# A two-layer mixer stack: first token units on unscaled input, and row sums behind the split

## The diff under test

The four token units now take gain times x, without the root, from a pair of tiles of six slices (`early`) that are written as each slice of the input lands; slices 6 and 7 reuse the places of 0 and 1 once the first unit is done. The root is put on at the eviction of their banks, as a scale per token (`token_rstd`). The sums over the features, per token column and spread over all partitions, run on TensorE after the first token unit. The normed slices are still made, for the units that follow, and the splits of units 1 to 3 move in between. Seven matmuls of the first high part into an unused bank stand ahead. In the feed-forward part the row sum of an entry follows the next unit's split instead of preceding it, the extra entries lie one unit later, and one more turn of VectorE's, ScalarE's and TensorE's loop is written out.

```diff
+EARLY = 6
...
+        def early_part(k):
+            if k >= EARLY:
+                act.wait_ge(K.unit_done.sem, K.unit_done.base + 1)
+            early_high.up(act.activation(early[0][:, k % EARLY, :], src[:, k, 0:S], ACT.Identity, scale=gain(k)))
+
         exp_and_log(act)
+        act.wait_ge(K.signals["gain_loaded"].sem, 16)
         for k in range(KD):
             if k % 2 == 0:
                 act.wait_ge(K.x_slice[k // 2].sem, 16)
+            if k < EARLY:
+                early_part(k)
             square.up(act.activation(t[:, k, :], src[:, k, 0:S], ACT.Square))
+        split_high(K, act, 0, 1)
         act.wait_ge(stat.sem, stat.base + 1)
-        link(act, K.act_step, act.activation(rstd, K.ps[0][:, :], ACT.Ln, bias=K.eps[:, 0:1], scale=1.0 / D))
+        link(act, K.act_step, act.activation(token_rstd, K.ps[5][:, 0:NT], ACT.Ln, bias=K.eps[:, 0:1], scale=1.0 / D))
+        token_ready.up(act.activation(token_rstd, token_rstd, ACT.Exp, scale=-0.5))
+        link(act, K.act_step, act.activation(rstd, K.ps[4][:, :], ACT.Ln, bias=K.eps[:, 0:1], scale=1.0 / D))
         rstd_ready.up(act.activation(rstd, rstd, ACT.Exp, scale=-0.5))
+        split_high(K, act, 0, 2)
+        for k in range(EARLY, KD):
+            early_part(k)
         for k in range(KD):
             act.wait_ge(scaled.sem, scaled.base + k + 1)
             high_ready.up(act.copy(dst[0][:, k, :], t[:, k, :]))
-            if k == 3:
-                split_high(K, act, 0, 1)
+            if k == 1:
+                split_high(K, act, 0, 3)
+
+    def sums(pe):
         pe.wait_ge(K.signals["loaded"].sem, K.signals["loaded"].n)
         pe.wait_ge(added.sem, added.base + 1)
-        stat.up(pe.matmul(K.ps[0][:, :], const(K, "ones"), rstd, start=True, stop=True))
+        for m in range(NT):
+            pe.matmul(K.ps[5][:, m:m + 1], rstd[:, m * P:m * P + P], const(K, "ones")[:, 0:1], start=True, stop=True)
+        stat.up(pe.matmul(K.ps[4][:, :], const(K, "ones"), rstd, start=True, stop=True))
 
     @K.block.vector
     def _(dve):
-        for k in range(1, KD):
+        def early_part(k):
+            dve.wait_ge(early_high.sem, early_high.base + k + 1)
+            early_low.up(dve.scalar_tensor_tensor(early[1][:, k % EARLY, :], src[:, k, 0:S], gain(k),
+                                                  early[0][:, k % EARLY, :].bitcast(F32), ALU.mult, ALU.subtract))
+
+        for k in range(KD):
+            if k < EARLY:
+                early_part(k)
+            if k == 0:
+                continue
             dve.wait_ge(square.sem, square.base + k + 1)
             ins = dve.tensor_tensor(rstd, t[:, 0, :] if k == 1 else rstd, t[:, k, :], ALU.add)
...
         added.up(ins)
+        split_low(K, dve, 0, 1)
+        dve.wait_ge(rstd_ready.sem, rstd_ready.base + 1)
+        split_low(K, dve, 0, 2)
+        for k in range(EARLY, KD):
+            early_part(k)
...
-                if k - 2 == 3:
-                    split_low(K, dve, 0, 1)
+            if k == 3:
+                split_low(K, dve, 0, 3)
...
+    @K.block.tensor
+    def _(pe):
+        pe.wait_ge(K.high_split.sem, 1)
+        for _ in range(7):
+            pe.matmul(K.ps[7][:, :], K.w_high[:, 0, 0:P], K.w_high[:, 0, 0:S], start=True, stop=True)
...
                     if m == 0:
-                        pe.wait_ge(norm_low.sem, norm_low.base + kt + 1)
-                    mm = three_products(pe, K.ps[m][:, :], tuple(x[:, kt, m * P:m * P + P] for x in h),
+                        pe.wait_ge(early_low.sem, early_low.base + kt + 1)
+                    mm = three_products(pe, K.ps[m][:, :], tuple(x[:, kt % EARLY, m * P:m * P + P] for x in early),
...
+            if j == 0:
+                sums(pe)
 
         for j in range(N_STEADY):
             for kt in range(KD):
+                if j == 0:
+                    pe.wait_ge(norm_low.sem, norm_low.base + kt + 1)
                 k_step(j, kt)
...
+        act.wait_ge(token_ready.sem, token_ready.base + 1)
...
-            tile_out.up(act.copy(v[:, m, :], K.ps[m][:, :]))
+            tile_out.up(act.activation(v[:, m, :], K.ps[m][:, :], ACT.Identity, scale=token_rstd[:, m:m + 1]))
...
-UP_MODS = range(RING, 9 * RING)
+UP_MODS = range(RING + 1, 9 * RING + 1)
...
-            K.entries, K.loop_first = entries(2 * KF, UP_MODS), 1
-        loops = ((1, 9), (9, 10)) if c_rows is not None else None
+            K.entries, K.loop_first = entries(2 * KF, UP_MODS), 2
+        loops = ((1, 2), (2, 9), (9, 10)) if c_rows is not None else None
...
-                if c_rows is not None and not isinstance(i, int):
-                    modulate(K, dve, rows_up, i, j, ds(i * RING + (j - RING), 1), mod_streams[0])
...
                 if not (opening and j == 1):
                     split_low(K, dve, i, j + 1)
+                if c_rows is not None and (not isinstance(i, int) or i == 1):
+                    column = slice(j, j + 1) if isinstance(i, int) else ds(i * RING + (j - RING), 1)
+                    modulate(K, dve, rows_up, i, j + 1, column, mod_streams[0])
                 convolve(i, j)
...
-                for a, b, streams in ((1, 5, (1, 0)), (5, 9, (0,))):
+                for a in (0, 1):
+                    for j in range(RING):
+                        unit(a, j)
+                for a, b, streams in ((2, 5, (1, 0)), (5, 9, (0,))):
...
+            gain = prm(K, "norm_g", 0, KD)
+            K.signals["gain_loaded"].up(act.dma_start(gain, dram["parameters"][:, 0:KD]), 16)
...
-            for dst, src in ((K.cst[:, :], dram["constants"]), (K.prm[:, :], dram["parameters"])):
+            for dst, src in ((K.cst[:, :], dram["constants"]), (K.prm[:, KD:], dram["parameters"][:, KD:])):
```

More of the change, by code:

```diff
@@ L282, in _, with first_norm @@
             sp.dma_start(K.ring[:, u % RING], K.w_units[u]).then_inc(K.slot_full[u % RING].sem, 16)
-def first_norm(K, src, dst, t, rstd, gain):
+EARLY = 6
+def first_norm(K, src, dst, t, rstd, gain, early, token_rstd):
     square, added, stat, rstd_ready, scaled, high_ready, low_ready = (K.signals[n] for n in (
         "square", "added", "stat", "rstd", "normed", "high_ready", "low_ready"))
+    early_high, early_low, token_ready = (K.signals[n] for n in ("early_high", "early_low", "token_rstd"))
     @K.block.scalar
     def _(act):
+        def early_part(k):
+            if k >= EARLY:
+                act.wait_ge(K.unit_done.sem, K.unit_done.base + 1)
+            early_high.up(act.activation(early[0][:, k % EARLY, :], src[:, k, 0:S], ACT.Identity, scale=gain(k)))
         exp_and_log(act)
+        act.wait_ge(K.signals["gain_loaded"].sem, 16)
         for k in range(KD):
@@ L310, in _ @@
             high_ready.up(act.copy(dst[0][:, k, :], t[:, k, :]))
-            if k == 3:
-                split_high(K, act, 0, 1)
-    @K.block.tensor
-    def _(pe):
+            if k == 1:
+                split_high(K, act, 0, 3)
+    def sums(pe):
         pe.wait_ge(K.signals["loaded"].sem, K.signals["loaded"].n)
         pe.wait_ge(added.sem, added.base + 1)
-        stat.up(pe.matmul(K.ps[0][:, :], const(K, "ones"), rstd, start=True, stop=True))
+        for m in range(NT):
+            pe.matmul(K.ps[5][:, m:m + 1], rstd[:, m * P:m * P + P], const(K, "ones")[:, 0:1], start=True, stop=True)
+        stat.up(pe.matmul(K.ps[4][:, :], const(K, "ones"), rstd, start=True, stop=True))
     @K.block.vector
     def _(dve):
-        for k in range(1, KD):
+        def early_part(k):
[7 more added lines that the diff above has]
+                continue
             dve.wait_ge(square.sem, square.base + k + 1)
@@ L327, in _ @@
         added.up(ins)
+        split_low(K, dve, 0, 1)
[3 more added lines that the diff above has]
+            early_part(k)
         dve.wait_ge(K.signals["loaded"].sem, K.signals["loaded"].n)
-        dve.wait_ge(rstd_ready.sem, rstd_ready.base + 1)
         for k in range(KD + 2):
@@ L336, in _ @@
                                                ALU.subtract))
-                if k - 2 == 3:
-                    split_low(K, dve, 0, 1)
+            if k == 3:
+                split_low(K, dve, 0, 3)
+    return sums
 def finish_norm(K, src, dst, parts, t, rstd, extra=None, warm=0, free=None):
@@ L1256, in stick_breaking_attention, with recur_and_project @@
     K.unit_used.n += 1
-def recur_and_project(K, pairs, p, v, h, scratch, small):
+def recur_and_project(K, pairs, p, v, h, scratch, small, early, sums, token_rstd):
     sig = K.signals
@@ L1352, in first_low @@
                           ALU.subtract).then_inc(K.unit_used.sem, 1)
-    norm_low = sig["low_ready"]
+    norm_low, early_low, token_ready = sig["low_ready"], sig["early_low"], sig["token_rstd"]
     normed_x = norm_low.base + KD
@@ L1768, in split_next @@
                 first_low(dve, N1T + j + 2)
-        for n in range(2, N1T + 1):
+        for n in range(4, N1T + 1):
             first_low(dve, n)
@@ L2798, in _ @@
                 dve.wait_ge(rows_ready.sem, rows_ready.n)
-                for j in range(RING):
```

(15 more changed lines are left out.)

## What the kernel has to compute

```python
def rms_norm(x, g):
    x32 = x.astype(jnp.float32)
    y = x32 * lax.rsqrt(jnp.mean(x32 * x32, axis=-1, keepdims=True) + RMS_EPS)
    return (y * g.astype(jnp.float32)).astype(x.dtype)
...
        h = rms_norm(x, norm_g[l])
        p = h @ w_in[l]
        (fq, fk, fv, fg, ff, sq, sk, sv, sg, rw, rg, lx, lg) = split_columns(p)
```

## The kernel as it stood

| What | Value |
|---|---|
| Median of 3 runs | 2099.38 us |
| Profiled execution, own time | 2091.42 us |
| Span of its profile | 2089.2 us |
| TensorE matmul, busy | 2022.1 us (97%), 11458 matmuls |
| VectorE, busy | 1290.9 us (62%) |
| ScalarE, busy | 733.6 us (35%) |
| Mean granted TensorE clock | 0.989 |

### Profiler output for the unedited kernel

How to read it: one execution, slowest core, us unless ns; L and a number is a source line. 1 busy time by engine, 2 the same in 40 slices (tenths; PEclk the granted TensorE clock), 3 DMA queues, 4 the chain that set the end, 5 groups by cost and what they waited for, 6 DMA issues and landing times.

```text
span 2089.2 us, 29950 instructions
## 1 busy us (share of the span) xinstructions
PE 2022.1 (97%) x11458; PEld 1641.1 (79%) x11458; DVE 1290.9 (62%) x2083; ACT 733.6 (35%) x1178; POOL 84.1 (4%) x156
## 2 busy tenths in 40 slices
PE   6999999999999899999999999999999999999999
PEld 4777776577788678788888888887787777888887
DVE  4764424657458684688877665546477747666644
ACT  4521112744346452411111122234365432222332
POOL 0001000000030000000000000000220000000000
PEclk9989998999999999999999999999999999999999
DMA  5212125522362301233443333332543022232232
GB/s 191 71 61 92 63 97 184 192 91 86 133 180 66 127 1 52 90 102 121 130 130 120 101 101 123 99 111 89 157 138 127 1 91 81 90 100 92 99 101 81
DMA packets 57523, 217.40 MB, mean 104 GB/s; under 512 B 7296, under 2 KB 7296, under 8 KB 56272
## 3 DMA queue, kind: packets, MB, share of 16 engines
q1 hardware_dynamic: 46752, 168.32, 24.5%
q0 software_dynamic: 9296, 44.86, 6.6%
q10 hardware_dynamic: 1376, 2.85, 0.4%
HBM read 200.78 MB, written 15.20 MB: 103 GB/s over the span
## 4 chain that ended last, share of the span: by engine, by line
PE 86%; DVE 8%; ACT 3%; issue 3%; DVEq 0%; ACTq 0%
PE psum L225 22%; PE psum L226 22%; PE psum L227 22%; PE psum L777 3%; PE psum L551 2%; PE psum L738 2%; PE psum L765 2%; PE psum L1474 1%; PE psum L1969 1%; PE psum L2097 1%; PE psum L233 1%; PE psum L554 1%; PE psum L2503 1%; PE psum L1500 1%; DVE neg_max L809 1%
## 5 line engine op out<-in xcount | busy, mean ns | idle before, releaser
L225 PE MATMUL psum<-h_high,unit_high 128*128 128x512 f32 (+1 forms) x1704 | 622.0, 365 | 7.6 <-DVE unit_low L454 4.3
L226 PE MATMUL psum<-h_low,unit_high 128*128 128x512 f32 (+1 forms) x1704 | 612.3, 359 | 0.0
L227 PE MATMUL psum<-h_high,unit_low 128*128 128x512 f32 (+1 forms) x1704 | 611.5, 359 | 0.0
L446 ACT CAST unit_high<-ring 128x1024 fp32r<-128x1024 f32 x194 | 203.4, 1049 | 574.9 <-PE psum L227 568.5
L225 PEld LDWEIGHTS psum<-h_high,unit_high 128*128 128x128 f32 x1704 | 321.8, 189 | 66.0 <-issue 8.8
L226 PEld LDWEIGHTS psum<-h_low,unit_high 128*128 128x128 f32 x1704 | 322.5, 189 | 49.2 <-issue 2.8
L227 PEld LDWEIGHTS psum<-h_high,unit_low 128*128 128x128 f32 x1704 | 322.3, 189 | 48.1
L454 DVE TENSOR_TENSOR unit_low<-ring,unit_high 128x1024 fp32r<-128x1024 f32 x194 | 236.9, 1221 | 193.5 <-ACT unit_high L446 193.5
L2757 DVE SCALAR_TENSOR_TENSOR conv_out<-psum,parameters,conv_out 128x511 f32<-128x511 f32 (+1 forms) x264 | 166.3, 658 | 21.6 <-DVE conv_out L2752 6.3
L2752 DVE TENSOR_SCALAR conv_out<-psum,parameters 128x512 f32<-128x512 f32 (+1 forms) x132 | 91.1, 718 | 122.1 <-PE psum L227 119.5
L850 ACT ACTIVATE probs<-psum,neg_max 128x768 f32<-128x768 f32 (+4 forms) x136 | 98.6, 728 | 129.8 <-DVE neg_max L809 117.6
(11 more groups left out here) (431 smaller groups left out, 2741.6 us busy)
## 6 DMA issues: line engine op xcount, KB each, us to landing
ring<-in_w_units SPq DMA_DIRECT2D x317, 512.0 KB, 3.4
stacked_heads<-head_parts POOLq DMA_DIRECT2D x48, 192.0 KB, 5.0
x_apart<-xT POOLq DMA_DIRECT2D x1, 3072.0 KB, 10.2
bias<-in_na_bias POOLq DMA_DIRECT2D x2, 1536.0 KB, 9.5
xT<-x_apart POOLq DMA_DIRECT2D x1, 3072.0 KB, 11.3
head_parts<-head_parts_high POOLq DMA_DIRECT2D x6, 384.0 KB, 5.9
head_parts<-p POOLq DMA_DIRECT2D x6, 384.0 KB, 5.9
xT<-in_x ACTq DMA_DIRECT2D x4, 512.0 KB, 6.5
```

What stands on the lines that cost most here:

```text
L225: pe.matmul(out, lh, rh, start=first, stop=False, skip_group_check=True)
L226: pe.matmul(out, lh, rl, start=False, stop=False, skip_group_check=True)
L227: return pe.matmul(out, ll, rh, start=False, stop=last, skip_group_check=True)
L446: act.copy(K.w_high[:, (K.unit + j) % 2], source).then_inc(K.high_split.sem, 1)
```

## Timing with the edit

The edit saved 0.57% of the run time.

The changed kernel took 2082.13 us (median of 19 runs, 2066.68 to 2090.06) beside 2091.47 us for the kernel before in the same rounds (2078.47 to 2099.54); the ratio is 0.9943, 95% interval 0.9925 to 0.996. That is 11.9 us of 2091.47, between 8.4 and 15.7. The ratio is not that of the two medians, which differ by 9.3 us (0.9955); the means of the runs give 0.9940. The profiled execution took 2072.73 us, its span 2070.4.

What follows compares the result with a forecast made beforehand. TensorE, busy 97% of the span, was taken as the bound; filling its idle time saves 7 us at the opening plus 3.6 in the first dense stage, about 10.6 of 2099.4, giving 2088 us, 2075 to 2094 in 8 cases of 10.

Steps and rivals of the forecast that it cites:

- The opening: Before and during the four token units: earlier first unit brings the next stage near 38 instead of 45.05 us, 7 us saved.
- The dummy matmuls: Ahead of the first token unit: seven matmuls raise its pace, so it starts near 10 and ends near 16.5 us.
- The row sums: First dense stage: with the split ahead of two row sums, all of TensorE's 3.6 us in 7 waits should go.
- VectorE has time left for what moved back: First dense stage: VectorE has room for the work put behind the split; no separate size given.
- The strongest way to slower: Row sums delay the convolution freeing PSUM banks; 2.4 us on each of 16 units costs 39 us, ending near 2127 us.

## Looking back

### Why the prediction was right, and where it was off

The forecast was 2088 us, 2075 to 2094, within 1% of before, from 10.6 us saved: 7 at the opening and 3.6 in the first dense stage. The time was 2082.13 us, the ratio 0.9943 (0.9925 to 0.996), or 11.9 us (8.4 to 15.7). The main cause is as forecast, idle TensorE time filled in two places: by the traces 6.3 us at the opening and about 5.4 us in the first dense stage (the rising half of the first feed-forward part), together 11.7 us. Each size was off, in opposite directions. That the time came 6 us below the forecast lies mostly in where the forecast started: it took the 10.6 us from 2099.4, a median of 3 runs, and the kernel before took 2091.47 in 19, from which the same sum gives 2080.9.

That 11.7 and 11.9 agree so closely is partly luck. With the opening alone changed the gain was 6.5 us, and with the row sums alone moved there was none (0.4 us slower, 4.6 slower to 4.0 faster): 6.1 together, where the whole change has 11.9. What stands between them, as far as the runs show it, is the pace told of at the end of this part.

**The opening: right in its mechanism, 0.6 us too much.** The forecast said that TensorE would start the first token unit near 10 us on slices without the root, finish near 16.5, wait for VectorE's total until 18.5 to 19, finish the sums near 20.5, and start the next stage near 38 instead of 45.05. It started at 10.28, ended near 16.6, waited 2.2 us until 18.79, finished the sums at 20.2, and reached the next stage at 38.68. The part that was off is the last: the token units ended at 37.6 instead of 37.3, and the forecast gave 0.7 us for the wait behind them, which was 1.10 us, for the low half of the next split. With the opening alone changed, that stage started at 38.68 us as well and the kernel was 0.31% shorter (interval 0.05% to 0.58%), 6.5 us.

**The dummy matmuls: credited, and without effect.** The forecast let them raise the pace of the first unit. They do, but the unit then only waits longer for the total: in the one execution without them it ran slowly until about 15 us, the wait was 0.7 instead of 2.2 us, and the next stage started at 39.03 us, 0.35 later, a delay that the first split already had.

**The row sums: the term that was mis-sized, 3.6 us where about 5.4 were to be had.** In the dense stage TensorE waited for the low half of a unit's split, which stood on VectorE behind two row sums. The forecast took the price from the wait rows, 7 waits of 3.6 us in all. Here a wait cost more than its row. This is the start of one such unit in the kernel before:

```profile
939.28 0.28 PE L226 MATMUL psum<-h_low,unit_high 128*128 128x256 f32 x1
939.39 0.28 PE L227 MATMUL psum<-h_high,unit_low 128*128 128x256 f32 x1
940.12 0.49 PE L225 MATMUL psum<-h_high,unit_high 128*128 128x512 f32 x1 [0.45 <-DVE unit_low L454]
940.45 0.39 PE L226 MATMUL psum<-h_low,unit_high 128*128 128x512 f32 x1
940.68 0.39 PE L227 MATMUL psum<-h_high,unit_low 128*128 128x512 f32 x1
```

The row says 0.45 us, but 0.73 us lie between two starts that otherwise lie 0.12 apart, and the next start comes after 0.33 instead of 0.23 us: about 0.7 us. The seven gaps sum to 5.58 us; less seven steps of 0.116 that is 4.8 us, and the slower second step adds 0.1 each, which makes 5.5. The stage lengths agree. Without waits it took 260.1 us with the 256-column matmuls 113.3 ns apart and 264.0 us with 117.8 ns. The kernel before took 268.5 us at a mean of 116.7 ns, where a line between those two gives 263.1: 5.4 us. With the opening alone changed it was 267.0 us at 114.9 ns, where the line gives 261.5: 5.5 us.

That the place of the sums does this, and that it shows in the time, was tested by giving two sums to the units that had one. Ahead of the split, TensorE waited 15 times for 7.2 us and the time was 0.43% over that of before (0.18% to 0.69%); behind it, no wait was left and it was 0.2% under (0.5% under to 0.1% over). Some 13 us lie between the two, an estimated 5 to 21.

**VectorE has time left for what moved back: right.** The strongest way to slower, convolutions that free the banks too late, did not come: TensorE has no wait in the stage, not even with the sums doubled and VectorE busy for 232 of 260 us.

**What the forecast left out: a pace that belongs to the execution.** With the row sums alone moved, the measured ratio was 1.0002 (0.9981 to 1.0022), so that a gain of 5.4 us (0.9974) lies just outside. The trace shows what can offset it. Its two feed-forward halves, the rising one with the row sums and the falling one behind it, ran at the slowest pace seen and took 533.6 us, only 2.1 less than the 535.7 us of before. In the kernel before the pace of the 256-column matmuls changed at 5 of the 7 waits; without waits it held through both halves in four of five traces and changed once, near 891 us, in the fifth. Two executions of the changed program itself took 524.0 and 533.6 us for these halves.

How often each pace fell can be estimated from the timed runs. A run's span times its mean granted clock leaves out, to about 1 us, what the lower clock level cost it. For the changed kernel that is 2047.6 us in the execution traced at the short pace and 2060.0 in the one at the long pace. Its 19 timed runs fall into two groups, 10 from 2045.1 to 2052.5 and 9 from 2056.9 to 2061.8. With the row sums alone moved, 1 run of 12 lies at 2053.3, and 11 lie from 2063.9 to 2070.1, the one traced at the long pace among them at 2063.9. So by this estimate nearly all of those runs had the long pace, and about half of the changed kernel's. Their mean is 3.0 us above that of the kernel before in the same rounds (2066.1 and 2063.2), so the long pace can account for the missing gain. The opening alone is 8.3 us below before by the same estimate, the doubled sums 5.3 us above it ahead of the split and 5.5 us below it behind the split. Why the long pace came so often with the row sums alone moved, and whether that is chance, stays open.

### What to carry to other kernels

Price a short TensorE wait by the distance between the matmul starts on both sides of it, and the step after it, not by the idle time of its row: here about 0.75 us for each 0.5 us. Work that only something later needs belongs behind the split that the next unit needs, as long as the engine has room: here that was some 13 us with the sums doubled, though none in the time where the sums alone were moved. Before a few microseconds between two profiles are put down to a change, mark the same points of the program in both and look at which stretches differ: here the two profiled spans differ by 18.8 us, of which 6.3 came from matmul pace, in lines that the change left alone as well as in its own. And where the clock differs between runs, compare span times mean granted clock as well: it showed two groups of runs here that the times alone hid.

### What the runs showed of the hardware

**More than one pace of the same matmul.** At the higher clock, 256-column matmuls in the feed-forward halves follow each other either 113.3 or about 118 ns apart, and mostly kept that for hundreds of microseconds while TensorE did not wait (with the doubled sums behind the split it changed once without a wait); after a wait the other pace could come. In two executions at the long pace the 512-column ones were slower too, 231.6 for 228.9 ns in the falling half; in the trace of before, at the long pace there as well, they took 228.8. At these places the changed kernel's trace has the short pace, the trace of before the long one:

```profile
1052.08 0.28 PE L225 MATMUL psum<-h_high,unit_high 128*128 128x256 f32 x1
1052.19 0.28 PE L226 MATMUL psum<-h_low,unit_high 128*128 128x256 f32 x1
1052.30 0.28 PE L227 MATMUL psum<-h_high,unit_low 128*128 128x256 f32 x1
1052.41 0.28 PE L225 MATMUL psum<-h_high,unit_high 128*128 128x256 f32 x1
...
1052.98 0.28 PE L227 MATMUL psum<-h_high,unit_low 128*128 128x256 f32 x1
```

```profile
1057.25 0.28 PE L225 MATMUL psum<-h_high,unit_high 128*128 128x256 f32 x1
1057.37 0.28 PE L226 MATMUL psum<-h_low,unit_high 128*128 128x256 f32 x1
1057.48 0.28 PE L227 MATMUL psum<-h_high,unit_low 128*128 128x256 f32 x1
1057.60 0.28 PE L225 MATMUL psum<-h_high,unit_high 128*128 128x256 f32 x1
...
1058.07 0.28 PE L226 MATMUL psum<-h_low,unit_high 128*128 128x256 f32 x1
```

Eight steps take 0.90 us in the first (0.1125 each), seven take 0.82 us in the second (0.117 each). What sets the pace was not tried. The Trainium skill, "TensorE: Matmul & The Clock Gate", section "Back-to-back issue gap", has N / 2.4 + 2.5 ns for an isolated gap, by which 256 columns would take an estimated 109.2 ns; both paces here are above it, and the measurement decides.

**The clock varies between executions by more than the change is worth.** Over the 19 timed runs of the changed kernel the mean granted clock lies between 0.981 and 0.993, by which the lower level cost a run an estimated 14 to 40 us (span times what the clock lacks of 1). Between unit splits 5 and 58, about 40 to 800 us, the granted clock was at 1.2 GHz instead of 2.4 for 20.5 us in one execution of the changed kernel and for 44.4 us in another, and this stretch took 753.0 and 760.9 us. Rows of nearly that stretch, first the execution with 44.4 us, then the one with 20.5 us:

```profile
39.00:800.00 761.00, 731.42 (x4744) 560.61 (x4743) 433.38 (x870) 313.07 (x623) 47.05 (x79) 0.97 0.31 102
```

```profile
39.00:793.00 754.00, 722.18 (x4747) 554.74 (x4746) 433.31 (x870) 313.72 (x624) 47.05 (x79) 0.99 0.30 103
```

The Trainium skill, "TensorE: Matmul & The Clock Gate", section "What's actually happening", says that the slow stretch at a start varies from run to run of the same kernel; by the two rows it does so later in a program too.
